# The first two weight units multiplied by column groups, between the transposes of the input tiles

## What was changed

Units 0 and 1 are computed as 12 pieces, `first_piece(n, e)`: column group n (368 columns, from under three tiles) of chunk e (e 0 and 1 are unit 0, e 2 and 3 unit 1), each into a bank of its own. The four pieces of a group follow the transposes of the group's three tiles; the tiles of the next group are transposed after each of its first three pieces. ScalarE copies each piece out by itself. The rounded part of the first two weight units is made by ScalarE and the rest by GpSimd after three and after five shifts. The loads of the input are cut as 1, 1, 1, 2, 3, 1 tiles, with the weight units between them. The order of the norm's steps on VectorE and ScalarE is written out. Apart from the part shown, three semaphores of a later norm are replaced by three others with an offset, and a later load of the same rows is cut in the new way.

```diff
@@ -160,6 +161,18 @@
+X_LOADS = ((0, 1), (1, 2), (2, 3), (3, 5), (5, 8))
+
+
+def x_load_of(t):
+    return (0, 1, 2, 3, 3, 4, 4, 4, 4)[t]
+
+
+def x_landings(t):
+
+    return 32 if t >= 5 else 16
...
@@ -445,11 +459,20 @@
                     for s in range(2):
                         split(s, 16 * i + 16, 2 * i + s - 1)
 
-            shift(0, h_sb, lb, range(4))
-            split(0, 16, None)
-            shift(0, h_sb, lb, range(4, NT))
+            def first_lo(u):
+                pool.wait_ge(w_rounded, u + 1)
+                for c in range(4):
+                    part = slice(512 * c, 512 * c + 512)
+                    last = pool.tensor_tensor(w_lo[:, u, part], raw[:, u, part], w_hi[:, u, part].bitcast(F32),
+                                              ALU.subtract)
+                last.then_inc(w_split, 1)
+
+            shift(0, h_sb, lb, range(3))
+            first_lo(0)
+            shift(0, h_sb, lb, range(3, 5))
+            first_lo(1)
+            shift(0, h_sb, lb, range(5, NT))
             pool.wait_ge(n_h, NT)
-            split(1, 16, None)
             split_units(2, U_PA - 1)
...
@@ -547,19 +570,23 @@
             sp.dma_start(lg[:, :], ln_p[0:1, :].broadcast_to((P, D))).then_inc(ln_in, 16)
             sp.dma_start(lb[:, :], ln_p[1:2, :].broadcast_to((P, D))).then_inc(ln_in, 16)
             sp.dma_start(pt_sb[:, :], page_table).then_inc(ln_in, 16)
-            load_x(2, 5, 2)
+            load_x(2, 3, 2)
             load_units(0, 1)
-            load_x(5, 8, 3)
+            load_x(3, 5, 3)
+            load_units(1, 2)
+            load_x(5, 8, 4)
             sp.dma_start(h_sb[0:80, 8, :], x_all[SEQ:T, :]).then_inc(x_in[4], 16)
-            load_units(1, 2)
             for b in range(DB):
                 sp.dma_start(pg_i[:, b:b + 1], page_table[:, NPG * b:NPG * b + NPG].rearrange("a j -> j a").broadcast_to(
                     (NPG, P // NPG)), allow_slow_non_contiguous=True).then_inc(d_cst, 16)
             for t in range(NT):
                 r = rows_of(t)
                 sp.wait_ge(n_h, t + 1)
-                sp.dma_start(h_d[P * t:P * t + r, :], h_sb[:r, t, :]).then_inc(h_out, 16)
-            sp.wait_ge(h_out, 16 * NT)
+                sp.dma_start(h_d[P * t:P * t + r, :], h_sb[:r, t, :]).then_inc(
+                    h_under[0] if t < 2 else h_under[1] if t < 5 else h_out, 16)
+            sp.wait_ge(h_under[0], 32)
+            sp.wait_ge(h_under[1], 48)
+            sp.wait_ge(h_out, 16 * (NT - 5))
             sp.wait_ge(ln_in, 48)
             load_units(2, 4)
...
@@ -860,16 +887,42 @@
 
 
             pe.wait_ge(consts, 7)
-            for t in range(NT):
+
+            def h_tile(t):
                 pe.wait_ge(n_h, t + 1)
-                if t >= 4:
-                    pe.wait_ge(lo_ok, t - 3)
-                transpose_tile(h_sb[:, t, :], rows_of(t), 2 * (t % 4), tr_ok)
-            pe.wait_ge(lo_ok, NT)
+                if t >= 2:
+                    pe.wait_ge(lo_ok, t - 1)
+                transpose_tile(h_sb[:, t, :], rows_of(t), 4 + 2 * (t % 2), tr_ok)
+
+            def first_piece(n, e):
+
+                u, c = e // 2, e % 2
+                if n == 0 and c == 0:
+                    pe.wait_ge(w_split, u + 1)
+                if n:
+                    pe.wait_ge(pre_ev, 4 * (n - 1) + e + 1)
+                if e == 0:
+                    pe.wait_ge(lo_ok, 3 * n + 3)
+                out, cols = ps[:, e, 0:N3], slice(N3 * n, N3 * n + N3)
+                for k in range(KC):
+                    at0 = (KC * c + k) * P
+                    hi, lo = w_hi[:, u, at0:at0 + P], w_lo[:, u, at0:at0 + P]
+                    pe.matmul(out, hi, xt_hi[:, k, cols], start=k == 0, stop=False)
+                    pe.matmul(out, hi, xt_lo[:, k, cols], start=False, stop=False)
+                    last = pe.matmul(out, lo, xt_hi[:, k, cols], start=False, stop=k == KC - 1)
+                last.then_inc(pre_mm if n < 2 else unit_done if c else half_done, 1)
+
+            for t in range(3):
+                h_tile(t)
+            for n in range(3):
+                for e in range(4):
+                    first_piece(n, e)
+                    if n < 2 and e < 3:
+                        h_tile(3 * n + 3 + e)
             barrier(pe, 1)
 
 
-            for u in range(4):
+            for u in range(2, 4):
                 unit_f(u % 2, u + 1, [2 * u + c - 1 if 2 * u + c >= 2 else None for c in range(2)])
...
@@ -1414,11 +1467,71 @@
                         act.activation(xt_hi[:, :, P * u:P * u + r], src[:, :, :r], ACT.Copy).then_inc(ok, 1)
 
 
-            norm(0, h_sb, tr_ok, hi_ok)
+            def root(t):
+                r = rows_of(t)
+                act.wait_ge(n_var, t + 1)
+                act.activation(small[:r, 2 + t % 2:3 + t % 2], small[:r, t % 2:t % 2 + 1], ACT.Sqrt).then_inc(n_std, 1)
+
+            def scaled(t):
+                r = rows_of(t)
+                act.wait_ge(n_shift, t + 1)
+                act.activation(h_sb[:r, t, :], h_sb[:r, t, :], ACT.Identity, bias=small[:r, 6 + t % 2:7 + t % 2],
+                               scale=small[:r, 4 + t % 2:5 + t % 2]).then_inc(n_z, 1)
+
+            def tile_hi(t):
+                r = rows_of(t)
+                act.wait_ge(tr_ok, t + 1)
+                src = flat[:, 2048 + 1024 * (t % 2):3072 + 1024 * (t % 2)].rearrange("p (k n) -> p k n", n=P)
+                act.activation(xt_hi[:, :, P * t:P * t + r], src[:, :, :r], ACT.Copy).then_inc(hi_ok, 1)
+
+            def first_hi(u):
+                act.wait_ge(raw_in[u], 16)
+                act.activation(w_hi[:, u, :], raw[:, u, :], ACT.Copy).then_inc(w_rounded, 1)
+
+            def first_out(n, e):
+                u, c = e // 2, e % 2
+                if n < 2:
+                    act.wait_ge(pre_mm, 4 * n + e + 1)
+                    if n == 0:
+                        act.wait_ge(h_under[u], 48 if u else 32)
+                else:
+                    chunk_ready(c, u + 1, u + 1)
+                act.activation(kT3[:, e, N3 * n:N3 * n + N3], ps[:, e, 0:N3], ACT.Copy).then_inc(
+                    pre_ev if n < 2 else evac, 1)
+
+            root(0)
+            root(1)
+            scaled(0)
+            root(2)
+            scaled(1)
+            scaled(2)
+            root(3)
+            first_hi(0)
+            scaled(3)
+            tile_hi(0)
+            root(4)
+            tile_hi(1)
+            scaled(4)
+            tile_hi(2)
+            first_hi(1)
+            for t in range(5, 8):
+                root(t)
+                first_out(0, t - 5)
+                scaled(t)
+                tile_hi(t - 2)
+            root(8)
+            first_out(0, 3)
+            scaled(8)
+            for t in range(6, 9):
+                first_out(1, t - 6)
+                tile_hi(t)
+            first_out(1, 3)
+            for e in range(4):
+                first_out(2, e)
             barrier(act, 1)
 
 
-            for e in range(8):
+            for e in range(4, 8):
...
@@ -1763,11 +1876,63 @@
 
 
             def x_landed(t):
-                dve.wait_ge(x_in[(0, 1, 2, 2, 2, 3, 3, 3, 4)[t]], 16)
+                dve.wait_ge(x_in[x_load_of(t)], x_landings(t))
                 if t == 2:
                     dve.wait_ge(ln_in, 48)
 
-            norm(0, h_sb, lg, x_landed, hi_ok, lo_ok)
+            def moments(t):
+                r = rows_of(t)
+                x_landed(t)
+                for half in range(2):
+                    dve.bn_stats(stats[:r, t % 2, half, :], h_sb[:r, t, 512 * half:512 * half + 512])
+                dve.drain()
+                dve.bn_aggr(mv[:r, t % 2, :], stats[:r, t % 2, :, :])
+                dve.drain()
+                dve.tensor_scalar(small[:r, t % 2:t % 2 + 1], mv[:r, t % 2, 1:2], EPS, None, ALU.add).then_inc(n_var, 1)
+
+            def factor(t):
+                r = rows_of(t)
+                inv = small[:r, 4 + t % 2:5 + t % 2]
+                dve.wait_ge(n_std, t + 1)
+                dve.reciprocal(inv, small[:r, 2 + t % 2:3 + t % 2])
+                dve.drain()
+                dve.tensor_scalar(small[:r, 6 + t % 2:7 + t % 2], mv[:r, t % 2, 0:1], inv, -1.0,
+                                  ALU.mult, ALU.mult).then_inc(n_shift, 1)
+
+            def gain(t):
+                r = rows_of(t)
+                dve.wait_ge(n_z, t + 1)
+                dve.tensor_tensor(h_sb[:r, t, :], h_sb[:r, t, :], lg[:r, :], ALU.mult).then_inc(n_g, 1)
+
+            def tile_lo(t):
+                dve.wait_ge(hi_ok, t + 1)
+                lo_part(slice(P * t, P * t + rows_of(t)), 2 + t % 2, lo_ok)
+
+            moments(0)
+            moments(1)
+            factor(0)
+            moments(2)
+            factor(1)
+            gain(0)
+            factor(2)
+            gain(1)
+            moments(3)
+            gain(2)
+            factor(3)
+            tile_lo(0)
+            moments(4)
+            tile_lo(1)
+            gain(3)
+            factor(4)
+            tile_lo(2)
```

(30 more changed lines are left out.)

## The computation

```python
hp = layer_norm(concat([meta, x_prompt]), ln_in_g, ln_in_b)
hs = layer_norm(x_sample, ln_in_g, ln_in_b)
q, k, v, qi, ki, wi, gq, gk, gv, og, a1, gt = split(h @ w_in, points, axis=-1)
...
```

## Baseline

| What | Before |
|---|---|
| time, median of 3 runs | 2766.33 us (2765.76 to 2767.3) |
| span of the profiled execution | 2768.7 us |
| TensorE matmuls busy | 2490.2 us (90%) |
| VectorE busy | 1341.5 us (48%) |
| ScalarE busy | 686.5 us (25%) |
| GpSimd busy | 751.9 us (27%) |
| chain that ended last, by engine | PE 66%, DVE 21%, ACT 3%, DMA 3% |
| PE busy tenths, first four of 40 slices | 3, 9, 7, 8 |

### Its profile

The page is one execution under the profiler, slowest core; times in us unless marked ns, Lnnn a source line. Parts: engine busy times, 40 slices in busy tenths (PEclk is TensorE's granted clock), DMA queues, the critical chain, the costliest instruction groups (busy, mean ns, idle before and its releaser), DMA issues.

```text
span 2768.7 us, 43058 instructions
## 1 busy us (share of the span) xinstructions
PE 2490.2 (90%) x16835; PEld 2197.0 (79%) x16835; DVE 1341.5 (48%) x2739; ACT 686.5 (25%) x1187; POOL 751.9 (27%) x582
## 2 busy tenths in 40 slices
PE   3978999995989998989978884999999999999996
PEld 2968888995878887867756663999889889898884
DVE  6036999998367776223354446234331222312227
ACT  3025211110334554212243333111301101011111
POOL 5221222232120100234411110235434434334343
PEclk9979999998999999999988995999999999999998
DMA  5132231221422210155544435240111110111101
GB/s 207 48 101 68 79 115 70 92 92 47 114 73 67 59 36 25 58 196 206 205 166 139 149 117 181 97 158 23 46 46 46 45 44 31 45 45 45 45 30 65
DMA packets 147817, 244.08 MB, mean 88 GB/s; under 512 B 42530, under 2 KB 115395, under 8 KB 138307
## 3 DMA queue, kind: packets, MB, share of 16 engines
q1 hardware_dynamic: 114050, 178.85, 19.8%
q0 software_dynamic: 9216, 33.56, 3.5%
q10 hardware_dynamic: 24384, 29.40, 3.0%
HBM read 180.01 MB, written 59.08 MB: 86 GB/s over the span
## 4 chain that ended last, share of the span: by engine, by line
PE 66%; DVE 21%; ACT 3%; DMA 3%; issue 3%; DVEq 2%; SPq 1%; POOL 1%; POOLq 0%; ACTq 0%; PEldq 0%
DVE masks L1860 7%; PE ps L1373 5%; PE ps L1374 5%; PE ps L1372 5%; PE ps L1353 4%; PE ps L1352 4%; PE ps L1354 4%; DVE maskS L1860 3%; PE ps L912 3%; PE ps L913 3%; PE ps L1039 3%; PE ps L914 3%; PE ps L1021 2%; PE ps L829 2%; PE ps L830 2%
## 5 line engine op out<-in xcount | busy, mean ns | idle before, releaser
L427 POOL TENSOR_TENSOR pool_go<-pool_go 128x1 f32<-128x1 f32 x73 | 16.8, 230 | 1652.6 <-PE ps L914 638.6
L2296 DVE TENSOR_TENSOR res<-res,ps 128x512 f32<-128x512 f32 (+1 forms) x270 | 184.8, 687 | 516.5 <-PE ps L1374 516.5
L432 POOL TENSOR_TENSOR w_lo<-raw,w_hi 128x512 fp32r<-128x512 f32 x292 | 383.9, 1346 | 21.6 <-issue 11.8
L912 PE MATMUL ps<-xt_hi,w_hi 128*128 128x368 f32 x768 | 260.5, 339 | 4.3 <-ACT kT L1462 4.2
L913 PE MATMUL ps<-xt_lo,w_hi 128*128 128x368 f32 x768 | 255.9, 333 | 0.0
L914 PE MATMUL ps<-xt_hi,w_lo 128*128 128x368 f32 x768 | 255.1, 332 | 0.0
L1353 PE MATMUL ps<-m_lo,w_hi 128*128 128x368 f32 x720 | 237.7, 330 | 0.0
L1354 PE MATMUL ps<-m_hi,w_lo 128*128 128x368 f32 x720 | 237.2, 329 | 0.0
L1352 PE MATMUL ps<-m_hi,w_hi 128*128 128x368 f32 x720 | 237.2, 329 | 0.0
L1372 PE MATMUL ps<-w_hi,a_hi 128*128 128x512 f32 (+1 forms) x576 | 227.0, 394 | 8.6 <-DVE res L2296 8.6
L1374 PE MATMUL ps<-w_lo,a_hi 128*128 128x512 f32 (+1 forms) x576 | 227.0, 394 | 0.0
(11 more groups left out here) (332 smaller groups left out, 5878.4 us busy)
## 6 DMA issues: line engine op xcount, KB each, us to landing
raw<-w_stream SPq DMA_DIRECT2D x73, 1024.0 KB, 4.9
qT_d<-kT ACTq DMA_DIRECT2D x48, 184.0 KB, 1.9
gate_d<-kT ACTq DMA_DIRECT2D x48, 184.0 KB, 1.9
gst<-gate_d SPq DMA_DIRECT2D x16, 552.0 KB, 4.9
gvog_d<-kT ACTq DMA_DIRECT2D x64, 128.0 KB, 1.9
qraw<-qT_d SPq DMA_DIRECT2D x64, 128.0 KB, 2.9
part_d<-gst SPq DMA_DIRECT2D x8, 552.0 KB, 3.4
pst<-part_d SPq DMA_DIRECT2D x8, 552.0 KB, 6.2
```

Of the source, the lines that this page charges most:

```text
L432: last = pool.tensor_tensor(w_lo[:, s, part], raw[:, s, part], w_hi[:, s, part].bitcast(F32), ALU.subtract)
L912: pe.matmul(out, hi, xt_hi[:, k, cols], start=k == 0, stop=False)
```

## Expected

The norm bounds the head until the first product, then TensorE; start near 29, products 47, transposes 11.5 and 7 more end units 0 and 1 near 95.5 us, 17 earlier, hence 2750 us, between 2743 and 2758.

## Timing with the edit

Faster: a run takes 0.62% less time than it did.

| What | Before | After |
|---|---|---|
| time, median of 4 runs | 2766.82 us (2765.76 to 2769.69) | 2748.50 us (2743.32 to 2748.99) |
| ratio to before, 95% interval | | 0.9938 (0.9922 to 0.9954) |
| span of the profiled execution | 2768.7 us | 2741.6 us |
| TensorE matmuls busy | 2490.2 us | 2480.1 us |
| first product of unit 0 starts | 62.80 us | 33.70 us |

The kernel is faster by 0.62%, some 18.3 us between the medians.

A forecast was written before the change was run, and what follows sets the result against it.

The forecast's parts named there:

- What bounds the head: At the head, TensorE waits for the norm until its first product at 62.80 us, and from there is itself the bound.
- The start of the pieces: First products of units 0 and 1: they begin near 29 instead of 62.8 us, behind the third tile's rest near 28.5.
- The third tile: Input load at the head: tile 2 no longer waits for a three-tile transfer and lands near 9.5 instead of 12.77 us.
- The first rest of the weights: GpSimd's work before the first piece: a rest of 5.92 us, done by 27 us.
- The transposes between the pieces: TensorE's work after the first piece starts: six tiles of transposes, 11.5 us, from 1.94 us per tile.
- The products: TensorE's work in units 0 and 1: 288 matmuls at 0.164 us, 47 us.
- the 61 in 10 us: TensorE's pace in busy stretches of the kernel before: 61 matmuls in 10 us.
- The 7 us for the slow beginning, the wait and the barrier: Added in units 0 and 1: pieces at slow pace, wait for tile 5's rest before group 1, last copies, barrier.
- The way to the slower side: Alternating pieces, transposes and waits keep TensorE slow; at 0.31 us per matmul units end near 130, kernel takes 2784 us.

## Afterwards

### Why the prediction was right, and which steps were off

The main cause is the overlap. With the split of the weights, the loads and the order of the norm as changed, but the pieces held until all nine tiles were ready, the kernel took 2768.5 us, 1.0014 of the kernel before, where the full change has 0.9938; the head (up to unit 2's first copy) grew by 24.6 us again. With the new split of the weights alone, in the old kernel, the ratio was 0.9989, with an interval that reaches 1, and the head 1.3 us shorter. With the rounding of the first weights back on GpSimd the kernel took 2745.7 us, as fast as with the whole change.

- **What bounds the head.** The prediction said that TensorE waits there for the norm, and is the bound from its first product on, so that what the head gains is kept. That held, but for one wait of 2.56 us in which the norm was the bound again: unit 2's first copy came 20.0 us earlier (105.76 against 125.72 us), and the median fell by 18.3 us, or 16.2 against 19 further runs of the kernel before, with 2750 us, 16 less, forecast.
- **The start of the pieces, forecast near 29 us: it missed, by 4.7 us.** It was 33.70 us. The count of steps on VectorE was right, but what stands between them was mis-sized. The forecast had 19 us from the third tile's landing to the end of its rest. Three statistics at 2.3 us and four multiplies and three rests at 1.22 us are 15.4 of them, so some 3.6 us were left for waits and small steps. The waits for ScalarE ahead of the three rests alone were 5.6 us (2.22, 1.18 and 2.22 us), and two multiplies took 3.30 and 1.88 us, not 1.22. The third tile landed at 10.31, not 9.5 us. The first rest of the weights, forecast by 27 us, was done at 28.03 us, and nothing waited for it.
- **The transposes between the pieces, forecast at 11.5 us: too dear.** The 1.94 us for a tile was read where a tile is transposed alone, in an idle stretch at TensorE's slow pace. Between products a tile cost 0.88 us of the chain, so six tiles about 5 us.
- **The products, forecast at 47 us.** They stood 0.168 us apart, which makes 48.4 us; the 61 in 10 us of the forecast counts products that lap over the ends of the stretch.
- **The 7 us for the slow beginning, the wait and the barrier.** The slow beginning cost some 2.8 us (20 products of 0.31 instead of 0.17 us), the wait for tile 5's rest 2.56 us, the way from the start of the last product (92.41 us) to that of unit 2's first (93.33 us) 0.9 us; in sum 6.3 us.
- **The way to the slower side** was that the alternation would keep TensorE at the slow pace. In the changed kernel it left that pace at about 40 us, 6 us after the first product, and kept the fast one over the transposes and over the wait of 2.56 us: the products from 57.95 us on stand 0.17 us apart. With the rounding of the first weights back on GpSimd it kept the fast pace over the transposes as well, but fell back after the wait for tile 5's rest, 2.43 us there, and 12 products took some 1.6 us longer. So the risk was there, at a single wait and small, and the profiled execution of the changed kernel escaped it.

The forecast's terms, 29 + 47 + 11.5 + 7, make 94.5 us for the end of the first two units, not the 95.5 that it gave. Unit 2's first product came at 93.33 us: 4.7 us more at the start and 1.4 of products, 6.5 us less of transposes and 0.7 of the rest. That these errors nearly cancel is luck. So is part of the closeness of the total: the head gained 20.0 us where 17 was forecast, and the difference is within what the rest of the program varies by.

### What to carry to other kernels

Where an engine stands idle behind a preparation that delivers in pieces, cut its first work along the dimension in which the pieces arrive, and start on the first few; here that was worth about 20 us of the head although the preparation itself became slower. Before removing a wait at a barrier, look for who arrives second to last: with only the weights' split made earlier, SyncE, the last to arrive, was done 3.1 us earlier (59.53 instead of 62.58 us), but the first product came only 1.5 us earlier, as VectorE had become the last. Take a duration from rows at the pace at which it will run; the same eight transposes took 1.94 us in an idle stretch and cost 0.88 us in a busy one. Where an engine that feeds the preparation also empties the results, look at what its copy waits for: ScalarE's first copy waited 5.24 us for TensorE, and the norm waited with it.

### What the runs showed of the hardware

VectorE's multiply of two tensors in SBUF and GpSimd's add did not run side by side. The multiply that started alone at 12.39 us took 1.21 us. The next one was issued at 13.88 us, 0.12 us after an add of 2.35 us had begun, and took 3.30 us: it ended at 17.18 us, 1.07 us after the add. The Trainium skill, "SBUF — State Buffer", section "SBUF: two separate sides", says that the two engines share one pair of ports, and that of a VectorE instruction with two SBUF inputs and a GpSimd instruction that reads SBUF, the one that starts first holds it to its end while the other is blocked; the trace agrees, with 2.1 us lost ahead of the first piece. The third multiply began at 18.81 us, during the add of 17.26 us (2.35 us), and took 1.88 us.

The profile's windows print a granted clock of 1.00 for 30 to 40 us of the kernel after, where most of the products stood 0.31 us apart. In the run with the rounding back on GpSimd, the same spacing, from 57.67 to 61.31 us, stands beside a printed clock of 0.53. So the beginning ran at the lower of the two levels too, and at the start of these traces the pace of the products, not the printed clock, tells the level.

A short wait can cost TensorE its clock, or not. Ahead of the second group it idled 2.56 us in the kernel after and went on at 0.17 us per product; it idled 2.43 us in the run with the rounding back on GpSimd and went on at 0.31 us, for 12 products.

The rest of the program varies from one execution to the next by as much as half of this change's gain, and more. From unit 2's first copy to the end the five profiled executions took 2643.0 (before), 2635.8 (after), 2632.4 (split alone), 2637.8 (pieces held) and 2631.4 us (rounding on GpSimd), each the span less the copy's start; the first and the third have the same code there and differ by 10.6 us. The 19 runs of the kernel before spread by 12.4 us. So of the 27.1 us between the two profiles, 20.0 are the head and 7.1 are behind it.
